# Nested branches, a rebuilt router, and large buffers placed at multiples of 2048 bytes, in a two-layer encoder kernel

## The edit

The small buffers and a filler of 56 floats now come first in each partition, and the large ones behind them. The logits are made by tile, in the orientation in which they are used, with the high and low halves of the router's weights side by side. The rows of the first expert are gathered unscaled, and scaled when they are copied from PSUM. Ranks and totals are summed in PSUM. The order in which ScalarE and VectorE split the weight slots around the router is altered. At the end, the passes for crowded experts are branches inside one another, with the wait for the last store behind the outermost of them.

```diff
+FRONT_FILL = 56
...
+        small = sb("small", [P, 320])
+        ident = sb("ident", [P, P])
+        ident_r = sb("ident_r", [P, P], F32R)
+        count_up = sb("count_up", [P, P])
+        before = sb("before", [P, P])
+        ones = sb("ones", [P, P])
+        wr = sb("wr", [P, KD * EXPERTS])
+        wr_hl = sb("wr_hl", [P, KD, 2 * EXPERTS], F32R)
+        best_index = sb("best_index", [P, 2, 8], U32)
+        plan = sb("plan", [P, 5], I32)
+        hot = sb("hot", [P, TILES, P], F32R)
+        next_row = sb("next_row", [P, 1], U32)
+        this_row = sb("this_row", [P, 1], U32)
+        fill = sb("fill", [P, FRONT_FILL])
...
-        small = sb("small", [P, 320])
...
-        ident = sb("ident", [P, P])
-        ident_r = sb("ident_r", [P, P], F32R)
-        count_up = sb("count_up", [P, P])
-        before = sb("before", [P, P])
-        ones = sb("ones", [P, P])
...
-        wr = sb("wr", [P, KD * EXPERTS])
-        wr_hl = sb("wr_hl", [P, KD, 2 * EXPERTS], F32R)
-        logitsT = sb("logitsT", [2 * EXPERTS, TILES * P])
-        stack = sb("stack", [2 * EXPERTS, EXPERTS])
...
-        best_index = sb("best_index", [P, 2, 8], U32)
-        plan = sb("plan", [P, 5], I32)
...
-        hot = sb("hot", [P, TILES, P], F32R)
-        next_row = sb("next_row", [P, 1], U32)
-        this_row = sb("this_row", [P, 1], U32)
...
+            def deliver(i, over=None):
 
                 pool.wait_ge(s["m_moved"], i + 1)
                 pool.wait_ge(s["m_res"], i + 2)
                 pool.indirect_dma_start(out, bass.IndirectOffsetOnAxis(ap=this_row[:, 0:1], axis=0), res[:, 0, :], None,
                                         bounds_check=SLOT_ROWS - 1, compute_op=ALU.add).then_inc(s["m_scattered"], LANDING)
+                if over is not None:
+                    with pool.If(extra > over):
+                        delivered(i)
+                        overflow(over + 1)
+                    pool.wait_ge(s["m_scattered"], LANDING * (i + 1))
+                    return
+                delivered(i)
...
-            deliver(EXPERTS - 1)
-            for v in range(1, MAX_OVER + 1):
-                with pool.If(extra > v - 1):
-                    if v < MAX_OVER:
-                        with pool.If(extra > v):
-                            fetch(EXPERTS - 1 + v)
-                    deliver(EXPERTS - 1 + v)
-
+
+            def overflow(v):
+
+                if v < MAX_OVER:
+                    with pool.If(extra > v):
+                        fetch(EXPERTS - 1 + v)
+                deliver(EXPERTS - 1 + v, v if v < MAX_OVER else None)
+
+            deliver(EXPERTS - 1, 0)
...
+                def rows_high_of(q):
+
+                    cut = slice(512 * q, 512 * q + 512)
+                    act.wait_ge(s["piece_ready"], PIECES * l + 2 * q + 2)
+                    nc.scalar.activation(rows_h[:, :, cut], hn[:, :, cut], ACT.Copy).then_inc(s["rows_high"], 1)
+
                 for t in range(TILES):
                     piece_high(0, t)
-                high_to(after + 5)
+                if l == 0:
+                    high_to(after + 5)
+                else:
+                    rows_high_of(0)
                 for t in range(TILES):
                     piece_high(1, t)
+                if l == 1:
+                    rows_high_of(1)
...
-            act.wait_ge(s["logitsT_psum"], 1)
-            nc.scalar.activation(logitsT[:, :], ps[0:2 * EXPERTS, 4, 0:TILES * P], ACT.Copy).then_inc(s["logitsT_read"], 1)
-            for t in range(TILES):
-                act.wait_ge(s["x_rs"], 3 * TILES + t + 1)
-                nc.scalar.activation(rows_h[:, t, :], hn[:, t, :], ACT.Copy, scale=rs_x[:, 3 * TILES + t:3 * TILES + t + 1])\
-                    .then_inc(s["rows_high"], 1)
-            act.wait_ge(s["route_chain"], MARGIN_AT)
-            nc.scalar.activation(emargin, margin, ACT.Exp).then_inc(s["emargin_ready"], 1)
...
+                    act.wait_ge(s["scale_read"], 1)
+                    nc.scalar.activation(first_rows[:, 512 * q:512 * q + 512], ps[:, 2 + q, :], ACT.Copy, scale=row_scale)\
                         .then_inc(s["m_rows_copied"], 1)
 
+            act.wait_ge(s["x_squared"], 4 * TILES)
+            copy_rows(0)
+            item_high(0)
+            high_to(DENSE_SLOTS + LEAD)
+            act.wait_ge(s["route_chain"], MARGIN_AT)
+            nc.scalar.activation(emargin, margin, ACT.Exp).then_inc(s["emargin_ready"], 1)
             for t in range(TILES):
...
-                low_to(after + 5)
...
+            def rows_low_of(q):
+
+                cut = slice(512 * q, 512 * q + 512)
+                dve.wait_ge(s["rows_high"], q + 1)
+                nc.vector.tensor_tensor(rows_l[:, :, cut], hn[:, :, cut], rows_h[:, :, cut].bitcast(F32), ALU.subtract)\
+                    .then_inc(s["rows_ready"], 1)
+
+            rows_low_of(0)
             dve.wait_ge(s["logits_psum"], 1)
-            r(nc.vector.tensor_copy(logits, ps[:, 7, 256:256 + TILES * EXPERTS].rearrange("p (t e) -> p t e", t=TILES)))
+            r(nc.vector.tensor_copy(picked, ps[:, 2:4, 0:EXPERTS]))
+            r(nc.vector.tensor_tensor(logits, picked, ps[:, 2:4, EXPERTS:2 * EXPERTS], ALU.add))
             nc.vector.max(best[:, 0, :], logits[:, 0, :])
             r(nc.vector.max(best[:, 1, :], logits[:, 1, :]))
             nc.vector.max_index(best_index[:, 0, :], best[:, 0, :], logits[:, 0, :])
             r(nc.vector.max_index(best_index[:, 1, :], best[:, 1, :], logits[:, 1, :]))
+            r(nc.vector.tensor_copy(best_at, best_index[:, :, 0:2]))
+            r(nc.vector.tensor_tensor(hits, count_up[:, 0:EXPERTS].unsqueeze(1).unsqueeze(1).broadcast_to([P, TILES, 2, EXPERTS]),
+                                      best_at.unsqueeze(3).broadcast_to([P, TILES, 2, EXPERTS]), ALU.is_equal))
+            nc.vector.tensor_tensor(chosen, first, second, ALU.add).then_inc(s["chosen_ready"], 1)
             r(nc.vector.tensor_tensor(margin, best[:, :, 1], best[:, :, 0], ALU.subtract))
-            r(nc.vector.tensor_copy(best_at, best_index[:, :, 0:2]))
-            for t in range(TILES):
-                for k, hit in enumerate((first, second)):
-                    i = nc.vector.tensor_scalar(hit[:, t, :], count_up[:, 0:EXPERTS], best_at[:, t, k:k + 1], None, ALU.is_equal)
-            r(i)
-            nc.vector.tensor_tensor(chosen, first, second, ALU.add).then_inc(s["chosen_ready"], 1)
-            dve.wait_ge(s["x_rs"], 4 * TILES)
-            r(nc.vector.tensor_tensor(margin, margin, rs_x[:, 3 * TILES:4 * TILES], ALU.mult))
-            assert chains["route_chain"] == MARGIN_AT
-            for t in range(TILES):
-                dve.wait_ge(s["rows_high"], t + 1)
-                nc.vector.scalar_tensor_tensor(rows_l[:, t, :], hn[:, t, :], rs_x[:, 3 * TILES + t:3 * TILES + t + 1],
-                                               rows_h[:, t, :].bitcast(F32), ALU.mult, ALU.subtract).then_inc(s["rows_ready"], 1)
+            rows_low_of(1)
+
+            rank = ps[:, 7, 64:80].rearrange("p (t e) -> p t e", t=TILES)
             dve.wait_ge(s["ranks_psum"], 1)
-            nc.vector.tensor_copy(ranks, ps[:, 7, 64:88]).then_inc(s["ranks_copied"], 1)
-            dve.wait_ge(s["ranks_copied"], 1)
-            nc.vector.tensor_tensor(ranks[:, 8:16], ranks[:, 8:16], ranks[:, 16:24], ALU.add).then_inc(s["ranks_copied"], 1)
-            dve.wait_ge(s["ranks_copied"], 2)
-            nc.vector.tensor_tensor(ranks[:, 16:24], ranks[:, 16:24], ps[:, 7, 88:96], ALU.add).then_inc(s["ranks_read"], 1)
-
-            rank = ranks[:, 0:16].rearrange("p (t e) -> p t e", t=TILES)
+            nc.vector.scalar_tensor_tensor(item_rank[:, :, 0:EXPERTS], rank, 1.0, chosen, ALU.add, ALU.mult)\
+                .then_inc(s["ranks_read"], 1)
             dve.wait_ge(s["ranks_read"], 1)
-            r(nc.vector.scalar_tensor_tensor(item_rank[:, :, 0:EXPERTS], rank, 1.0, chosen, ALU.add, ALU.mult))
             r(nc.vector.tensor_scalar(item_rank[:, :, 0:EXPERTS], item_rank[:, :, 0:EXPERTS], -1.0, None, ALU.add))
...
             make_hot(0)
+            dve.wait_ge(s["x_rs"], 4 * TILES)
+            r(nc.vector.tensor_tensor(margin, margin, rs_x[:, 3 * TILES:4 * TILES], ALU.mult))
+            assert chains["route_chain"] == MARGIN_AT
+            low_to(DENSE_SLOTS + 1)
+            dve.wait_ge(s["scale_psum"], 1)
+            nc.vector.tensor_copy(row_scale, ps[:, 5, 0:1]).then_inc(s["scale_read"], 1)
             low_to(DENSE_SLOTS + LEAD - 1)
+            item_low(0)
+            low_to(DENSE_SLOTS + LEAD)
+            dve.wait_ge(s["totals_psum"], 1)
+            r(nc.vector.tensor_copy(totals, ps[:, 6, 0:EXPERTS]))
...
-            pe.wait_ge(s["stack_made"], 1)
             pe.wait_ge(s["ident_r_made"], 1)
+
+            def logits_of(t, q):
+
+                for k in range(4 * q, 4 * q + 4):
+                    cut = slice(t * P, (t + 1) * P)
```

(92 more changed lines are left out.)

## What the kernel has to compute

```python
def swiglu(h, wg, wu, wd):
    return jnp.matmul(jax.nn.silu(jnp.matmul(h, wg)) * jnp.matmul(h, wu), wd)

def moe(h, w_router, wg, wu, wd):
    t = h.reshape(-1, h.shape[-1])
    logits = jnp.matmul(t, w_router).astype(jnp.float32)
    top_v, top_i = lax.top_k(logits, TOP_K)                  # 2 of 8
    gates = jax.nn.softmax(top_v, axis=-1)
    combine = jnp.sum(jax.nn.one_hot(top_i, N_EXPERTS) * gates[..., None], axis=1)
    y = jnp.zeros_like(t)
    for e in range(N_EXPERTS):
        y = y + combine[:, e:e + 1] * swiglu(t, wg[e], wu[e], wd[e])   # wg, wu: 1024 x 3584
    return y.reshape(h.shape)
...
for l in range(2):
    h = rms_norm(x, g_mix[l])
    proj = jnp.matmul(h, w_in[l])                            # 1024 x 2304
    ...                                                      # mixers a, b, c -> mix
    x = x + jnp.matmul(mix, w_out[l])
    h = rms_norm(x, g_ffn[l])
    x = x + (swiglu(h, w_gate_d[0], w_up_d[0], w_down_d[0]) if l == 0
             else moe(h, w_router[0], w_gate_e[0], w_up_e[0], w_down_e[0]))
```

## The kernel as it stood

| | |
|---|---|
| time, median of 3 | 1424.67 us |
| time of the profiled execution | 1422.72 us |
| span of the profiled execution | 1420.9 us |
| TensorE (PE) busy | 1387.8 us, 98% |
| VectorE (DVE) busy | 1111.1 us, 78% |
| ScalarE (ACT) busy | 919.2 us, 65% |
| GpSimd (POOL) busy | 178.7 us, 13% |
| HBM read | 424.99 MB |
| chain of waits, share on TensorE | 93% |

### One profiled run, no edit

The page is one execution under the profiler, slowest core; times in us unless marked ns, Lnnn a source line. Parts: engine busy times, 40 slices in busy tenths (PEclk is TensorE's granted clock), DMA queues, the critical chain, the costliest instruction groups (busy, mean ns, idle before and its releaser), DMA issues.

```text
span 1420.9 us, 19300 instructions
## 1 busy us (share of the span) xinstructions
PE 1387.8 (98%) x7288; PEld 1170.9 (82%) x7288; DVE 1111.1 (78%) x929; ACT 919.2 (65%) x756; POOL 178.7 (13%) x196
## 2 busy tenths in 40 slices
PE   8999999999979999999999999999999999999996
PEld 7989999999967888888888888888888888887885
DVE  6776444457688988888798888889889888987882
ACT  5555444445658777777676777777767767776772
POOL 5431000006128600000000000000000000000000
PEclk9999999999998999999999999999999999999998
DMA  9436555544248998999999899999989989999992
GB/s 370 169 108 238 181 181 184 187 160 164 100 149 334 356 369 347 402 364 368 361 391 372 351 394 365 357 381 375 381 341 401 361 346 404 367 372 351 375 365 60
DMA packets 61968, 433.48 MB, mean 305 GB/s; under 512 B 7153, under 2 KB 7153, under 8 KB 11202
## 3 DMA queue, kind: packets, MB, share of 16 engines
q1 hardware_dynamic: 57314, 415.27, 75.5%
q0 software_dynamic: 4576, 17.09, 4.1%
HBM read 424.99 MB, written 7.34 MB: 304 GB/s over the span
## 4 chain that ended last, share of the span: by engine, by line
PE 93%; DVE 3%; ACT 1%; issue 1%; DMA 0%; POOL 0%; SPq 0%; ACTq 0%; DVEq 0%; POOLq 0%
PE ps L1502 29%; PE ps L1504 29%; PE ps L1503 29%; PE ps L1882 2%; DVE low L1005 1%; PE ps L1620 1%; PE ps L1853 1%; PE ps L1601 0%; DVE relb L1104 0%; DMA raw<-in_w_in 0%; PE ps L1618 0%; PE ps L1756 0%; PE ps L1590 0%; PE ps L1560 0%; ACT relb L733 0%
## 5 line engine op out<-in xcount | busy, mean ns | idle before, releaser
L1419 DVE TENSOR_TENSOR low<-raw,high 128x2048 fp32r<-128x2048 f32 x309 | 703.4, 2289 | 115.0 <-ACT high L942 113.5
L942 ACT ACTIVATE high<-raw 128x2048 fp32r<-128x2048 f32 x310 | 595.0, 1919 | 209.9 <-PE ps L1504 92.0
L1502 PE MATMUL ps<-high,item_h 128*128 128x512 f32 x904 | 361.1, 399 | 3.6 <-issue 3.6
L1504 PE MATMUL ps<-high,item_l 128*128 128x512 f32 x904 | 356.7, 395 | 0.0
L1503 PE MATMUL ps<-low,item_h 128*128 128x512 f32 x840 | 331.3, 394 | 0.0
L1502 PE MATMUL ps<-high,part_h 128*128 128x512 f32 x520 | 206.0, 396 | 0.0
L1504 PE MATMUL ps<-high,part_l 128*128 128x512 f32 x520 | 205.4, 395 | 0.0
L1503 PE MATMUL ps<-low,part_h 128*128 128x512 f32 x520 | 205.3, 395 | 0.0
L1502 PEld LDWEIGHTS ps<-high,item_h 128*128 128x128 f32 x904 | 170.2, 188 | 41.7 <-issue 4.2
L1504 PEld LDWEIGHTS ps<-high,item_l 128*128 128x128 f32 x904 | 170.0, 188 | 39.9
L1503 PEld LDWEIGHTS ps<-low,item_h 128*128 128x128 f32 x840 | 158.2, 188 | 35.4
(11 more groups left out here) (244 smaller groups left out, 1408.0 us busy)
## 6 DMA issues: line engine op xcount, KB each, us to landing
raw<-in_w_down_e SPq DMA_DIRECT2D x112, 1024.0 KB, 6.2
raw<-in_w_gate_e SPq DMA_DIRECT2D x104, 1024.0 KB, 5.8
raw<-in_w_up_e SPq DMA_DIRECT2D x104, 1024.0 KB, 5.5
raw<-in_w_in SPq DMA_DIRECT2D x17, 1024.0 KB, 5.9
raw<-in_w_gate_d SPq DMA_DIRECT2D x11, 1024.0 KB, 4.8
raw<-in_w_up_d SPq DMA_DIRECT2D x11, 1024.0 KB, 4.8
raw<-in_w_down_d SPq DMA_DIRECT2D x11, 1024.0 KB, 4.8
raw<-in_w_out SPq DMA_DIRECT2D x8, 1024.0 KB, 4.8
```

The costliest lines, as they stand in the source:

```text
L942: nc.scalar.activation(high[:, split_place(j), :], raw_at(j), ACT.Copy)\
L1419: nc.vector.tensor_tensor(low_at(j), raw_at(j), high[:, split_place(j), :].bitcast(F32), ALU.subtract)\
L1502: nc.tensor.matmul(out_, xh, wh, start=start, stop=False)
L1504: return nc.tensor.matmul(out_, xl, wh, start=False, stop=stop)
```

## On the chip

The kernel now needs 1.4% less time.

| | before | after |
|---|---|---|
| time, median | 1425.05 us (1423.39 to 1425.97, 4 runs) | 1404.26 us (1403.38 to 1405.85, 4 runs) |
| ratio of the times | | 0.9859, 95% interval 0.9848 to 0.9871 |
| span of the profiled execution | 1420.9 us | 1401.9 us |
| TensorE busy | 1387.8 us, 98% | 1371.8 us, 98% |
| first expert matmul starts | 434.29 us | 432.55 us |

The kernel became 20.8 us faster, 1.4%. The two profiled executions differ by 19.0 us, and their spans say where: 1.74 us before the experts, 17.04 us in the expert stage, 0.2 us behind it. The two busy shares are the same 98%, so they show nothing of this.

A forecast was written before the change was run, and what follows sets the result against it. Outside the router, TensorE was taken to bound the kernel, busy 98% of the span. The sum was written 1424.7 - 3 (router) - 2 (tail) = 1419.5, about 1394 if placement helps; predicted 1419 us, range 1391 to 1423.

The forecast's parts named there:

- 3 us in the router: Router stage before the experts: shorter chain of steps lets TensorE begin the experts near 431 us, some 3 us earlier, carrying to the end.
- 2 us at the end: After the last scatter is issued: one branch beside the transfer instead of three on GpSimd behind the landing, estimated 2 us less.
- placement: Expert matmuls: if buffer placement sets their spacing, 4032 matmuls gain 0.0065 us each, 26 us; chance 4 in 10.
- The gather: Router: the 3.75 us gather, started before the row scales are there, begins near 424.5 us instead of 427.28.
- The way to the other side: Expert matmuls: aligned slots read by three engines collide, each of 4032 takes 0.002 us longer, ending at 1428 us; slower 0.05.

## Afterwards

### Why the prediction was right in direction and wrong in size

The prediction gave 1419 us as the likeliest time, with a gain of 3 us in the router and 2 us at the end, and kept placement out of that case. Its sum, 1424.7 less 5, makes 1419.7 and not the 1419.5 that it wrote, which matters little. 1404.26 us was measured: the gain was 20.8 us, not about 5.

**The main cause is the distance between the weights and the streamed slots.** TensorE starts a matmul of 512 columns every 0.2273 us if the buffer of the weights and that of the streamed slots stand a multiple of 256 bytes apart within a partition, and every 0.2325 us if they stand 128 bytes off such a multiple, as they did before the change. The 4032 such matmuls of the experts are on the path that bounds the kernel. With the placement alone the kernel took 1405.3 us; with a filler of 384 bytes alone in the kernel before, which makes that distance a multiple of 256 and leaves the streamed slots where they were, 1405.3 us; with the weights of the changed kernel moved by 128 bytes, 1423.8 us; moved by 256 bytes, 1404.1 us in one run. The kernel before took 1424.6 us beside the first three of these.

**Placement was left out of the likeliest case: this is the step that failed.** The prediction had seen that matmuls of one shape start 0.227 us apart with some weights and 0.234 us with others, but said that nothing in its rows ties this to addresses. It gave placement 4 in 10, put it at nothing in the sum, and let it count in the range alone. Placement alone was worth 19.3 us (1424.6 to 1405.3), the router, the branches and the tail together 1.4 us by the medians (1424.6 to 1423.3), which is within the noise. The trace of before did tie the two step lengths to the place of a buffer. With the same weights `item_h`, matmuls that stream `low` lasted 394 ns and those that stream `more_low` 389 ns, with steps of 0.2325 and 0.227 us, side by side in the same stage. Shape, weights and clock were equal; the place of the streamed buffer was not. Reading the groups by buffer would have given a reason to put placement into the likeliest case.

**The size of the placement term was too high, 26 us.** It took 0.0065 us per matmul from two short stretches, of 16 and 21 steps. The mean over the stage is 0.0051 us, or 20.6 us. The stage became 18.2 us shorter with placement alone, of which a stretch at half the clock took back about 1.5 us, and 19.8 us shorter with the 384 bytes of filler. So 1394 us was too low for the case with placement as well.

**The router's 3 us "that carries to the end" did not carry.** TensorE reached the experts 1.74 us earlier (2.10 us with router and branches alone). But the new order scales the rows after the first expert's rows are ready, so their stores leave at 436.4 us instead of 428.3, when the DMA engines are about to be fully busy with weights: they took 11.1 us to land instead of 3.1. In the first expert two of TensorE's steps then took 1.8 and 0.6 us instead of 0.227. With router and branches alone the kernel took 1423.3 us, a ratio of 0.9994 (0.9984 to 1.0004): no gain. With the scaling moved ahead in the changed kernel the waits vanished. The time was 1402.1 us, 2.1 us lower, which four runs of each do not set clear of the spread. Whether the stores or ScalarE's order of work made the waits, that run does not separate.

**The gather was sized without its new products.** The start of the product that gathers the first expert's rows moved from 427.28 to 424.76 us, as forecast. But it took 4.62 us instead of 3.75 with the two products for the scale inside it.

**The tail's 2 us were 0.2 us.** The prediction counted the three branches behind the last store as part of a tail of 8.9 us, and took 2 us off it. From ScalarE's last copy to the end the span ran 12.4 us before and 12.2 us after. From the issue of the last store to its landing are 6.0 and 6.2 us of that. The three branches took 0.5 us together in the trace of before (1416.6 to 1417.1 us), and the wait of 3.6 us behind them for GpSimd's work to drain stayed. The 8.9 us that the prediction named run from the end of the store's issuing instruction; from its start at 1410.49 us they are 10.4.

**The way to the other side, collisions of aligned slots, did not come.** The prediction allowed for 0.002 us more per matmul when the streamed slots are aligned. With 512 columns the aligned slots of the changed kernel had steps of 0.2274 us, and of 0.2325 us with the weights 128 bytes away. With 256 columns, in the dense block, the steps did grow from 0.1186 to 0.1199 us. But they followed the distance here too: 0.1187 us with aligned slots and the weights 128 bytes away, 0.1199 us with the 384 bytes of filler. It cost next to nothing: from its first matmul to its last the block of 1056 took 181.48 us before (116.57 to 298.05) and 181.57 us after (117.05 to 298.62).

### What to carry to other kernels

Where TensorE bounds a kernel, read the distance between matmul starts by pairs of buffers, not its busy share: a slow pair beside a fast one of the same shape points to placement. Then put the buffers of weights and streamed operand a multiple of 256 bytes apart in the partition, which may take a filler of a few hundred bytes, and measure, since the best distance for 256 columns was not that for 512. To test such a cause, move one of the two buffers alone, by a filler, and then back by another amount. Work that is moved out of an idle stretch, such as a store, may hit the stage behind it when the DMA engines are full there; look at what its issue time becomes before counting a gain.

### What the runs showed of the hardware

Mean steps between matmul starts at a granted clock of 1.00, float32 with a weight load of 128 x 128 each, by the distance modulo 256 bytes from the streamed buffer on to that of the weights, which is named (`x2` is `x_h` and `x_l` in the traces):

| distance | 512 columns | 256 columns |
|---|---|---|
| 0 | 0.2271 us (`part`) | 0.1199 us (`x2`) |
| 64 | 0.2335 us (`cturned`) | |
| 128 | 0.2328 us (`part`) | 0.1186 us (`x2`) |
| 192 | 0.2290 us (`cturned`) | |

The rows for 64 and 192 come from the 24 matmuls per product with `cturned` as weights in the output projections (66 steps each). They followed the distance and not the address: 0.2290 us in the kernel before and with the weights 128 bytes away, where the distance is 192; 0.2335 us in the kernel after and with the 384 bytes, where it is 64. Whether TensorE's two reads meet in the memory, and how, no run shows. The difference does not need the DMA engines: near the end, with their share at 0.00 and ScalarE and VectorE done, 21 steps were 0.2338 us each before and 0.2267 us after, beside 0.2325 and 0.2274 us over the whole stage.

The Trainium skill, page "TensorE: Matmul & The Clock Gate", section "Back-to-back issue gap", has a gap of N / 2.4 + 2.5 ns for an isolated matmul of N columns at the full clock; from it comes an estimate of 215.8 ns for 512 columns. The same section has about 131 ns per matmul for a stream of pairs of weight load and matmul with 512 columns. This kernel's steps, in such pairs and in float32, are 227.3 and 232.5 ns, above both; the measurement decides. The page "SBUF — State Buffer" of the Trainium skill, section "Who interferes with whom", gives TensorE two read ports to SBUF that are independent, one for the moving operand and one for the weights. Read as a rule on time, this would leave no effect of the distance between the two operands; the measured steps differ by 5 ns with it, and the measurement decides.
